# Attention in a hybrid diffusion step: a unit's products with the values ahead of the next unit's transposes

## Chip, cores and metric

One core of one Trainium2 chip runs the whole step in one launch. The metric is the device time of one execution in microseconds (us), as the median of several runs.

## What is computed

Two trunk layers, each a mixer sub-layer (Hyena long convolution, Mamba-2 scan, windowed attention, merged by gates) and a feed-forward sub-layer. The change lies in the attention of the mixer, which for each block of 128 queries is:

```python
def attend(q, k, v, mask, sink):
    s = jnp.einsum('bqkgd,bskd->bkgqs', q.astype(F32), k.astype(F32)) * (HEAD_DIM ** -0.5)
    if mask is not None:
        s = jnp.where(mask, s, -jnp.inf)
    sk = sink.astype(F32)[None, :, :, None, None]
    m = jnp.maximum(jnp.max(s, axis=-1, keepdims=True), sk)
    e = jnp.exp(s - m)
    prob = e / (jnp.sum(e, axis=-1, keepdims=True) + jnp.exp(sk - m))
    o = jnp.einsum('bkgqs,bskd->bqkgd', prob, v.astype(F32))
    return o.astype(q.dtype)
```

There are 128 context tokens, which read only themselves, and 512 latent tokens, which read 128 cached context keys and the keys within 128 positions. There are 8 query heads and 2 key/value heads of 64.

## The kernel before

Tokens are cut into 5 tiles of 128: tile 0 is the context, tiles 1 to 4 the latents. The attention works in 20 units (UNITS, L970): unit n is query tile b = n // 4 and head pair t = n % 4, that is one query head of each of the two key/value groups. Tile 0 has one key tile, tiles 1 and 4 three (the cached context and two of the band), tiles 2 and 3 four. So units 0 to 3 have one key tile, 4 to 7 three, 8 to 15 four and 16 to 19 three.

Each engine runs its own written-out list of instructions in order and waits on semaphores that count what another engine has done. A unit passes through these steps:

- TensorE, scores(n) (L1296 to 1309): the queries times the keys into an accumulator slot; one matmul a group for one key tile (L1302), two for more (L1305, L1306).
- VectorE, softmax_max(n) (L1849): mask and maximum of both groups into one of three buffers, S_sb[n % 3] (L1857).
- ScalarE, exps(n) (L2172): the exponentials of both groups, in place (L2179). It also waits for GpSimd, which writes the sink's column (L2428) once the transposes of unit n-3 have read that buffer.
- VectorE, softmax_scale(n) (L1861): the reciprocal of the sums (L1865) and the scaling by it (L1868).
- TensorE, turn_probs(n) (L1347): the scaled probabilities are transposed, one 128x128 block per group and key tile (L1353), into a slot.
- ScalarE, probs_turned(n) (L2235): the copy of that slot into PT_sb[n % 3] (L2242).
- TensorE, values(n) (L1357): the values times the transposed probabilities, one matmul per key tile and group (L1365).
- VectorE, attended(n) (L1871): the copy of the result out of its slot (L1874).

The order on each engine sets who waits. TensorE's round n is scores(n), turn_probs(n-2), values(n-3). VectorE's is softmax_max(n), softmax_scale(n-1), attended(n-3):

```python
                for n in range(2, len(UNITS) + 3):
                    if n < len(UNITS):
                        softmax_max(n)
                    if n <= len(UNITS):
                        softmax_scale(n - 1)
                    if n >= 3:
                        attended(n - 3)
```

ScalarE's is exps(n), probs_turned(n-2). The accumulator memory is cut into four slots, which take() (L593) hands out in turn: a group that takes a slot waits until the reader of the group four takes earlier (VectorE, "V", or ScalarE, "S") has finished. So the order of the groups on TensorE also says which reader a group waits for. Behind the loop TensorE goes on with the dense products of the gates (L669).

The kernel runs this loop twice, once in each layer.

Of the kernel before, what the change touches and what calls it, by code (L numbers as in the profile page):

```python
# [256 lines left out]
def programs(nc, A, O, env):  # L257
# [128 lines left out]
    mix = tiled(arena, DFT_AT, 8)  # L386

    A_WIDTH = [T * nf for _, nf in FPARTS]
    a_hi = [tiled(arena_parts, 0, nf) for _, nf in FPARTS]
    a_lo = [tiled(arena_parts, T * nf, nf) for _, nf in FPARTS]  # L390
    ffn_gate = [arena[:, a:a + T] for a in (18944, 19584, 15360, 16000)]
    PARTS_AT = {"z": (5120, 7168), "up0": (12800, 14848), "up1": (2560, 16896)}
# [200 lines left out]
    def take(pe, *name, reuse=None):  # L593

        key = Tn.key(*name[1:])
        s = order[0] if reuse is None else [u and u[1] for u in uses].index(reuse)
        if uses[s]:
            engine, old = uses[s]
            if engine == "V":
                pe.wait_ge(vector_done, Vc.at(old))  # L600
            else:
                pe.wait_ge(scalar_done, Sc.at(old))
        uses[s] = name[0], key
        order.remove(s)
        order.append(s)
        Tn.named[("slot",) + key] = s
        return s
# [364 lines left out]
    def key_tiles(b):  # L972

        return [0] if b == 0 else [-1] + list(range(max(1, b - 1), min(NT, b + 2)))
# [4 lines left out]
    with nc.Block() as block:  # L979

        @block.tensor
        def _(pe):
# [48 lines left out]
            for l in range(DEPTH):  # L1031
# [264 lines left out]
                def scores(n):  # L1296
                    b, t = UNITS[n]
                    s = take(pe, "V", "max", n)
                    for g in range(2):
                        q = qT[t][64 * g:64 * g + 64, b * P:(b + 1) * P]  # L1300
                        if b == 0:
                            m = pe.matmul(slot(s)[:, 512 * g:512 * g + 128], q, kT[64 * g:64 * g + 64, 0:P], start=True, stop=True)  # L1302
                        else:
                            lo, hi = max(1, b - 1), min(NT, b + 2)
                            pe.matmul(slot(s)[:, 512 * g:512 * g + 128], q, kcT[64 * g:64 * g + 64, :], start=True, stop=True)  # L1305
                            m = pe.matmul(slot(s)[:, 512 * g + 128:512 * g + 128 + (hi - lo) * P], q,  # L1306
                                          kT[64 * g:64 * g + 64, lo * P:hi * P], start=True, stop=True)
                    Tn(m.then_inc(tensor_done, 1), "scores", n)
# [38 lines left out]
                def turn_probs(n):  # L1347
                    b, t = UNITS[n]
                    pe.wait_ge(vector_done, Vc["probs", n])
                    s = take(pe, "S", "PT", n)  # L1350
                    for g in range(2):
                        for j in range(n_keys(b)):
                            m = pe.transpose(slot(s)[:, 512 * g + 128 * j:512 * g + 128 * (j + 1)],  # L1353
                                             S_sb[n % 3][:, g, 128 * j:128 * (j + 1)], K("ident"))
                    Tn(m.then_inc(tensor_done, 1), "PT", n)

                def values(n):  # L1357
                    b, t = UNITS[n]
                    pe.wait_ge(scalar_done, Sc["PT", n])
                    s = take(pe, "V", "att", n)  # L1360
                    kt = key_tiles(b)
                    for j, c in enumerate(kt):
                        v = v_ctx if c < 0 else v_att[:, c, :]
                        for g in range(2):
                            m = pe.matmul(slot(s)[64 * g:64 * g + 64, 0:128], v[:, 64 * g:64 * g + 64],  # L1365
                                          PT_sb[n % 3][:, g, 128 * j:128 * (j + 1)], start=j == 0, stop=j == len(kt) - 1)
                    Tn(m.then_inc(tensor_done, 1), "att", n)

                for n in range(len(UNITS) + 3):
                    if n == 4:  # L1370
                        pe.wait_ge(vector_done, Vc["rope", 4])
                        pe.wait_ge(scalar_done, Sc["kcT"])
                    if 2 <= n < len(UNITS):
                        scores(n)
                    if 2 <= n < len(UNITS) + 2:
                        turn_probs(n - 2)
                    if n >= 3:
                        values(n - 3)

                for b in range(3):  # L1380
                    for oq in range(4):
# [1243 lines left out]
```

## Time and profile before

| what | value |
|---|---|
| median of 3 runs | 2614.75 us (2614.25 to 2619.32) |
| the profiled execution | 2623.04 us, of which its span from first to last instruction is 2621.2 us |
| TensorE's matmuls busy | 2530.2 us, 97% of the span |
| VectorE, ScalarE, GpSimd busy | 47%, 32%, 9% |
| attention loop, layer 0, first transpose to last values | 442.14 to 495.53 us, 53.39 us |
| the same, layer 1 | 1732.64 to 1786.97 us, 54.33 us |
| mean granted clock of TensorE | 0.984 of full speed |

PE is TensorE's matmuls and PEld its weight loads, DVE is VectorE, ACT ScalarE and POOL GpSimd. A row of the timeline merges instructions of one line that follow each other: when the first started, how long until the last one's end, and, in brackets, the idle time of that engine before it and whose work ended that. The ends of matmuls are modelled, so the start of the next group says better when one was through.

### The profile page before, as it was taken

What the parts mean: (1) busy time and instruction counts of PE and PEld (TensorE: products, weight loads), DVE (VectorE), ACT (ScalarE), POOL (GpSimd) and SP (SyncE); (2) the same over time, 40 slices, a digit from 0 to 9 for tenths busy, and PEclk for the clock granted to TensorE, in tenths of its full rate; (3) what the DMA queues carried; (4) which work ended last, traced back from release to release, by engine and by line L of the source; (5) the groups of instructions that cost most, each with busy time, mean ns of one, the idle gap of its engine ahead of it and who ended that gap; (6) DMA issues with size and microseconds to landing.
All of it is one profiled execution on the core that took longest, in us unless ns stands there. A gap on an engine that the chain in (4) does not pass through costs nothing. (4 is left out here: it accounts for less than half of the span.)

```text
span 2621.2 us, 39110 instructions
## 1 busy us (share of the span) xinstructions
PE 2530.2 (97%) x17091; PEld 2291.3 (87%) x17091; DVE 1225.5 (47%) x1829; ACT 832.1 (32%) x1232; POOL 231.7 (9%) x182
## 2 busy tenths in 40 slices
PE   6989999999999999999999998999999999999997
PEld 4948757899998999999988686769999989999997
DVE  3687778623234322323367777784222352222225
ACT  4433222612235322121364332244222362211122
POOL 0031311001111000000001303200011200000000
PEclk8999999999999999999999999999999999999999
DMA  7331111133433232323214221012332321222221
GB/s 253 105 109 66 42 35 67 39 112 109 121 98 96 80 101 93 101 93 101 81 46 140 70 85 35 19 67 64 114 121 81 113 65 65 84 70 89 65 81 41
DMA packets 215200, 223.88 MB, mean 85 GB/s; under 512 B 29544, under 2 KB 205104, under 8 KB 214134
## 3 DMA queue, kind: packets, MB, share of 16 engines
q1 hardware_dynamic: 215030, 221.38, 26.8%
q8 instruction: 135, 2.21, 0.4%
q14 instruction: 35, 0.29, 0.0%
HBM read 212.71 MB, written 8.65 MB: 84 GB/s over the span
## 5 line engine op out<-in xcount | busy, mean ns | idle before, releaser
L669 PE MATMUL ps<-arena_parts,weights_parts 128*128 128x320 f32 x8768 | 1513.9, 310 | 1.5 <-DVE arena L1556 1.5
L669 PEld LDWEIGHTS ps<-arena_parts,weights_parts 128*128 128x128 f32 x8768 | 1340.0, 188 | 25.5 <-DVE modulation L1454 6.6
L549 DVE TENSOR_TENSOR weights_parts<-weights,weights_parts 128x2048 fp32r<-128x2048 f32 (+2 forms) x134 | 272.0, 2030 | 763.6 <-ACT weights_parts L541 763.6
L669 PE MATMUL ps<-normed_parts,weights_parts 128*128 128x320 f32 x2528 | 575.5, 309 | 0.0
L669 PEld LDWEIGHTS ps<-normed_parts,weights_parts 128*128 128x128 f32 x2528 | 424.6, 188 | 0.0
L541 ACT CAST weights_parts<-weights 128x2048 fp32r<-128x2048 f32 (+2 forms) x134 | 224.3, 1674 | 253.0 <-PE ps L669 145.9
L640 PE MATMUL ps<-arena_parts,weights_parts 128*128 128x320 f32 x768 | 123.2, 315 | 1.9 <-DVE arena_parts L1959 1.9
L2445 POOL TENSOR_TENSOR normed<-normed 128x320 f32<-128x320 f32 (+1 forms) x24 | 28.9, 1203 | 1037.4 <-ACT normed L2348 973.2
L640 PEld LDWEIGHTS ps<-arena_parts,weights_parts 128*128 128x128 f32 x768 | 114.7, 188 | 6.4 <-DVE arena_parts L1959 2.9
L1972 DVE TENSOR_TENSOR act<-arena,ps 128x640 f32<-128x640 f32 x40 | 32.8, 821 | 175.0 <-PE ps L669 175.0
L652 PE MATMUL ps<-arena_parts 128*128 128x320 f32 x448 | 95.8, 320 | 13.7 <-DVE arena_parts L804 9.5
L2331 ACT CAST arena_parts<-act 128x640 fp32r<-128x640 f32 x44 | 31.8, 727 | 238.5 <-DVE act L1972 237.3
L2273 ACT ACTIVATE arena<-ps 128x640 f32<-128x640 f32 x48 | 33.8, 704 | 220.4 <-PE ps L669 220.4
L2438 POOL TENSOR_TENSOR arena<-arena 128x640 f32<-128x640 f32 x32 | 53.8, 1682 | 505.4 <-DVE arena L1923 496.4
L1733 DVE TENSOR_TENSOR arena<-arena 128x512 f32<-128x512 f32 x112 | 93.9, 879 | 1.3
L652 PEld LDWEIGHTS ps<-arena_parts 128*128 128x128 f32 x448 | 74.5, 192 | 17.3 <-DVE arena_parts L804 10.5
L2326 ACT ACTIVATE arena<-ps 128x640 f32<-128x640 f32 x40 | 28.2, 706 | 188.1 <-PE ps L669 187.9
L2390 POOL TENSOR_TENSOR arena<-const,arena 128x1024 f32<-128x1024 f32 x20 | 45.5, 2282 | 314.2 <-ACT weights L2087 252.6
L2179 ACT ACTIVATE arena<-arena 128x385 f32<-128x385 f32 (+2 forms) x80 | 48.7, 610 | 71.6 <-DVE arena L1857 71.3
L1191 PE MATMUL ps<-arena,residual 128*128 128x512 f32 x160 | 69.6, 592 | 0.0
L1991 DVE TENSOR_TENSOR arena<-arena,ps 128x640 f32<-128x640 f32 x32 | 26.3, 822 | 86.6 <-PE ps L669 86.6
L1191 PEld LDWEIGHTS ps<-arena,residual 128*128 128x128 f32 x160 | 30.3, 190 | 37.3 <-issue 35.9
(281 smaller groups left out, 2636.9 us busy)
## 6 DMA issues: line engine op xcount, KB each, us to landing
weights<-in_w_in_dram SPq DMA_DIRECT2D x48, 1024.0 KB, 5.4
weights<-in_ada_w_dram SPq DMA_DIRECT2D x40, 1024.0 KB, 6.5
weights<-in_ffn_w_gate_dram SPq DMA_DIRECT2D x22, 1024.0 KB, 5.4
weights<-in_ffn_w_up_dram SPq DMA_DIRECT2D x22, 1024.0 KB, 5.4
weights<-in_ffn_w_down_dram SPq DMA_DIRECT2D x24, 768.0 KB, 4.2
weights<-in_w_out_dram SPq DMA_DIRECT2D x8, 1024.0 KB, 5.0
residual_dram<-residual SPq DMA_DIRECT2D x2, 2560.0 KB, 12.0
residual<-residual_dram SPq DMA_DIRECT2D x2, 2560.0 KB, 9.4
```

The source lines that it names most:

```text
L541: Sc(sc.copy(part_view(m, 0), raw_view(n)).then_inc(scalar_done, 1), "hi", m)
L549: Vc(dve.tensor_tensor(part_view(m, 1), raw_view(n), part_view(m, 0).bitcast(F32), ALU.subtract) .then_inc(vector_done, 1), "part", m)
L640: m = pe.matmul(dst, a[:, k, at:at + P], x[k][:, lo:hi], start=k == 0 and i == 0, stop=k == n - 1 and i == 2)
L652: m = pe.matmul(dst, a[:, k, at:at + P], x[k][:, lo:hi], start=k == 0 and i == 0, stop=k == KD - 1 and i == 2)
L669: m = pe.matmul(tokens(s)[0:cols, lo:hi], a[:, k, oc], x[k][:, lo:hi], start=k == 0 and i == 0, stop=k == n - 1 and i == 2)
L1191: m = pe.matmul(slot(s)[:, at:at + 512], K(kind + "_fwd", table, table + P), rhs[:, 1 + abs(r), :], start=r == residues[0], stop=r == resi ...
L1733: Vc(dve.tensor_tensor(out, a, b, how).then_inc(vector_done, 1), *name)
L1972: Vc(dve.tensor_tensor(act[f % 2], ffn_gate[f % 4], tokens(used("fup", f)), ALU.mult) .then_inc(vector_done, 1), "fup", f)
L2179: Sc(sc.activation(with_sink, with_sink, ACT.Exp, scale=-1.0, bias=stat[:, n, g:g + 1], accum_out=stat[:, n, 2 + g:3 + g]).then_inc(scalar ...
L2273: Sc(sc.activation(sig[g % 3], tokens(used("gate", oq, b, o)), ACT.Sigmoid) .then_inc(scalar_done, 1), "gate", oq, b, o)
L2390: Gp(pool.tensor_tensor(dA_tri[:, r, :].rearrange("p (h n) -> p h n", h=HEADS), tri, d, ALU.mult) .then_inc(pool_done, 1), "dA_tri", c, r)
L2438: Gp(pool.tensor_tensor(merged[:, m, :], merged[:, m, :], part[i % 2], ALU.add).then_inc(pool_done, 1), "added", i)
```

## The change

In each round TensorE issues the values of unit n-3 before the transposes of unit n-2, in place of after them. The lists of the other engines stay as they are. The slots are handed out in the new order, so the groups also change which earlier reader they wait for.

```diff
                     if 2 <= n < len(UNITS):
                         scores(n)
+                    if n >= 3:
+                        values(n - 3)
                     if 2 <= n < len(UNITS) + 2:
                         turn_probs(n - 2)
-                    if n >= 3:
-                        values(n - 3)
```

## Rows read from the trace of the kernel before

**Rows 1.** Windows, both loops: stretch, length; PE, PEld, DVE, ACT, POOL busy; clock; DMA.
```profile
442.14:495.53 53.39, 50.54 (x493) 35.26 (x493) 41.96 (x148) 38.43 (x94) 3.19 (x17) 0.97 0.16 55
1732.64:1786.97 54.33, 51.85 (x493) 35.96 (x493) 42.07 (x148) 38.44 (x94) 3.19 (x17) 0.94 0.15 53
```
**Rows 2.** Waits in layer 0's loop: who waited for whom, us, times, longest.
```profile
PEld ps L1365 <- ACT arena L2242: 4.3, 14, 0.6
...
PE ps L1353 <- DVE arena L1868: 3.0, 4, 1.7
...
PE ps L1365 <- ACT arena L2242: 1.2, 4, 0.4
```
**Rows 3.** Timeline of layer 0, one round of units with four key tiles.
```profile
467.76 1.09 PE L1353 MATMUL ps<-const,arena 128*128 128x128 f32 x8
467.88 0.75 DVE L1857 CUSTOM_DVE_ANT_0 arena<-ps,const,sinks 128x512 f32<-128x512 f32 x1 [0.72 <-PE ps L1306]
...
468.78 1.09 PE L1365 MATMUL ps<-arena 128*64 128x128 f32 x16
...
469.35 0.73 ACT L2179 ACTIVATE arena<-arena 128x513 f32<-128x513 f32 x1 [0.93 <-DVE arena L1857]
...
469.80 0.50 PE L1305 MATMUL ps<-arena,act 64*128 64x128 f32 x4
...
470.23 0.28 DVE L1874 COPY arena<-ps 128x128 f32<-128x128 f32 x1
...
470.78 0.99 ACT L2242 COPY arena<-ps 128x1024 f32<-128x1024 f32 x1
...
470.88 1.09 PE L1353 MATMUL ps<-const,arena 128*128 128x128 f32 x8
...
471.91 1.09 PE L1365 MATMUL ps<-arena 128*64 128x128 f32 x16
```
**Rows 4.** Timeline of layer 0, units with three key tiles.
```profile
452.87 0.78 ACT L2242 COPY arena<-ps 128x768 f32<-128x768 f32 x1
...
453.79 0.88 PE L1365 MATMUL ps<-arena 128*64 128x128 f32 x12 [0.38 <-ACT arena L2242]
...
485.23 0.50 PE L1305 MATMUL ps<-arena 64*128 64x128 f32 x4
...
486.09 0.87 PE L1353 MATMUL ps<-const,arena 128*128 128x128 f32 x6
486.22 0.62 DVE L1857 CUSTOM_DVE_ANT_0 arena<-ps,const,sinks 128x384 f32<-128x384 f32 x1 [0.58 <-PE ps L1306]
...
486.90 1.09 PE L1365 MATMUL ps<-arena 128*64 128x128 f32 x16
...
487.42 0.62 ACT L2179 ACTIVATE arena<-arena 128x385 f32<-128x385 f32 x1 [0.70 <-DVE arena L1857]
...
488.63 0.78 ACT L2242 COPY arena<-ps 128x768 f32<-128x768 f32 x1
```
**Rows 5.** Timeline of TensorE, start and end of layer 0's loop.
```profile
443.27 0.44 PE L1353 MATMUL ps<-const,arena 128*128 128x128 f32 x2 [0.28 <-DVE arena L1868]
443.85 0.44 PE L1365 MATMUL ps<-arena 128*64 128x128 f32 x4
444.21 0.63 PE L1305 MATMUL ps<-arena,act 64*128 64x128 f32 x4
...
451.24 0.44 PE L1365 MATMUL ps<-arena 128*64 128x128 f32 x4
...
492.15 0.88 PE L1365 MATMUL ps<-arena 128*64 128x128 f32 x12 [0.29 <-ACT arena L2242]
...
495.53 0.56 PE L669 MATMUL ps<-arena_parts,weights_parts 128*128 128x320 f32 x2
```
**Rows 6.** Windows around the first fall of the clock in the loop.
```profile
440.00:444.00 4.00, 1.86 (x14) 1.07 (x16) 3.86 (x22) 3.06 (x13) 0.38 (x2) 1.00 0.99 410
444.00:448.00 4.00, 4.00 (x26) 2.33 (x24) 2.55 (x11) 1.98 (x8) 0.19 (x1) 0.57 0.96 347
```

## Prediction

> **What bounds the kernel now.** I read the windows of the attention loop first, then its waits, then one round of it in the timeline. The two windows hold the loop of layer 0 and that of layer 1 with the same counts of instructions; in both TensorE is busy some 95% of the time, VectorE 79% and ScalarE 72% [rows 1]. So TensorE sets the pace, and the 51 to 52 us of the loop that it works can't be shortened by an order. What an order can change is who waits. The waits say how near that is: in layer 0 the matmuls of the values waited four times, 1.2 us in all, for ScalarE's copy of the turned probabilities, and their weight loads 14 times, so that copy comes just in time in most rounds; the transposes waited four times for VectorE's scaling, 3.0 us, of which 1.7 is one wait at the very start [rows 2].
>
> In the timeline I call unit n's scores S(n), its transposes P(n), its products with the values A(n). TensorE now runs S(n), P(n-2), A(n-3). In a round of units with four key tiles it has no gap: P 467.76, A 468.78, S 469.80, P 470.88, A 471.91, that is 1.03 for P, 1.02 for A, 1.08 for S, 3.13 a round [rows 3]. Beside it runs a chain over the other engines: the S that ended at 467.76 lets VectorE's mask and maximum start at 467.88 (0.12), ScalarE's exponentials start at 469.35 (1.47 later), ScalarE's copy follows at 470.78 (1.43), and the values start at 471.91 (1.13). These are 4.15 us from the end of S(n) to the start of A(n-2), because ScalarE takes exps(n) ahead of the copy of PT(n-2). In that time TensorE does P, A, S, P: 4.16 us. The chain just fits.
>
> **The change part by part.** No instruction is added or removed. A(n-3) now stands between S(n) and P(n-2). Three things follow.
>
> First, the values lose cover. From the end of S(n) to the start of A(n-2) TensorE now has only A(n-3), P(n-2) and S(n+1), 1.02 + 1.03 + 1.08 = 3.13 us, against a chain still 4.15 long, for the orders of VectorE and ScalarE are unchanged. (P(n-2) itself ends 2.05 us and one wait after S(n), in time for the copy, which the exponentials hold up until 3.02.) What is queued behind the waiting A is P and the next S, so the next maximum is late too. A closed path sets the pace: A(m), P(m+1), S(m+4), then maximum and exponentials of unit m+4, the copy of unit m+2, A(m+2). It covers two rounds. With four key tiles it takes 1.02 + 1.03 + 1.08 + 3.02 + 1.13 = 7.28 us, where two rounds now take 6.25: half a microsecond more a round.
>
> Not all units have four tiles: units 0 to 3 have one, 4 to 7 and 16 to 19 three, 8 to 15 four. With three, S takes 0.86 (485.23 to 486.09) and P 0.81 (to 486.90); the head of the chain takes 0.13 (to 486.22) + 1.20 (to 487.42) + 1.21 (to 488.63) = 2.54 us, and copy to values 0.92 (452.87 to 453.79) [rows 4]. A at three tiles I take as P, 0.81, as the two agree at four; A of one tile is 0.36 (443.85 to 444.21) [rows 5]. The path then goes:
> A(3) to A(5): 0.36 + 0.81 + 0.86 + 2.54 + 0.92 = 5.49.
> A(5) to A(7): 0.81 + 0.81 + 1.08 + 3.02 + 0.92 = 6.64.
> A(7) to A(9): 0.81 + 1.03 + 1.08 + 3.02 + 1.13 = 7.07.
> A(9) to A(11) and to A(13): 7.28 each.
> A(13) to A(15): 1.02 + 1.03 + 0.86 + 2.54 + 1.13 = 6.58.
> A(15) to A(17): 1.02 + 0.81 + 0.86 + 2.54 + 0.92 = 6.15.
> Together 46.49 us. Now A(3) starts at 451.24 and A(17) at 492.15, 40.91 us [rows 5]. That is 5.58 more.
>
> Second, the tail. Without further scores the order is A(17), P(18), A(18), P(19), A(19): each transpose is followed at once by the values that need its copy. A, P, 0.12 to the copy (taken as from S to VectorE) and 0.92 to the values are 0.81 + 0.81 + 0.12 + 0.92 = 2.66; twice that and the last A are 6.13 us. Now it is 492.15 to 495.53, 3.38. That is 2.75 more.
>
> Third, the start. P(1) now runs at 443.27; behind A(0), which can't be earlier than its copy, it starts at 444.21 and pushes S(4), now at 444.21, by its own length [rows 5]. The delay of A(3) is bounded by 0, since nothing ahead of it gets earlier, and by the 0.94 that P(1) loses. I take 0.4, near the 0.36 of one P, because the later rounds hang on S(4) and S(5).
>
> **The accumulator slots.** Four are handed out in turn, so moved groups wait for other readers: P(n-2) for VectorE's copy of A(n-4) in place of a maximum, S(n) for the copy of PT(n-4), A(n-3) for the maximum of n-1. A(n-4) has waited for that copy already, and that maximum ends 1.59 us after S(n-1), three groups before A(n-3). VectorE's copy of a finished A ends 2.63 us after its maximum started (467.88 to 470.23 and 0.28) [rows 3], 2.75 after S(n-1), and P(n-2) comes four groups, at least 4.15 us, after S(n-1). Cover of 1.4 us, so I cost it at nothing; without cover it is that 0.28 a round, 20 rounds, some 5.6 us a layer. GpSimd's sink column waits for P(n-3), which now ends as S(n) starts; its 0.19 us lie under S(n) and the maximum. No DMA is issued in the loop by the moved step, and SP's queue is not passed.
>
> **The clock.** The low stretch at the loop's start stays: 440 to 444 us had TensorE busy 1.86 of 4 us, at full clock (2.4 GHz), and the next 4 us were granted 0.57, mostly the 1.2 GHz level [rows 6]. There A(0) was waiting already and the change makes this start no denser. Later in the loop the pauses would be half a microsecond on average, about one where one round of two takes both, with TensorE busy 3.13 of 3.64 us, 86%. That lies between the 95% of now and the 47% of 440 to 444, so the rows bound it from both sides: no fall, or falls as at 444. I take no fall, since 86 is nearer to 95. The Trainium skill speaks against this in "TensorE: Matmul & The Clock Gate", section "A second HAM failure mode: psum-queue depth-cycling": short pauses between groups of matmuls, if frequent, make the clock swing between its levels. By that rule the sum would be the price of the second rival below; by the rows of now it is what follows.
>
> **The sum.** A layer loses 0.4 + 5.58 + 2.75 = 8.73 us, both 17.5. Behind the loop TensorE goes straight on to the gates' dense products at 495.53, so nothing there gives it back. The profiled execution took 2623.04 us (its span 2621.2) and would take 2640.5. It lies 8.3 us above the median of the three runs shown, 2614.75; the loop's loss is the same in each, so I predict 2632.2 us, 0.67% slower.
>
> **The rivals.** (a) No change: the copy is not late, and the transposes' waits go. For it: P now has 4.15 us of cover for VectorE's scaling, and 1.3 of the 3.0 us of those waits, the ones after the start, may vanish: 2.6 us in both layers, 2612.2 us. It decides from where the chain is under 3.13 us in place of 4.15; against it stand the 14 just-in-time weight loads with a whole P more of cover. Chance 0.10.
> (b) The clock falls within the loop too. A stretch like 444 to 448 loses 0.43 of 4 us, 1.7; in layer 1 the loop's mean clock of 0.94 over 54.33 us makes 3.3. One to three such falls a layer on top of the 17.5 add 5 to 13 us in all: 2637 to 2645. For it: pauses in nearly every round; against it: layer 0's mean of 0.97 leaves out 1.6 of 53.39 us, no more than 444 to 448 alone lost, so the other waits of the loop, 0.38 us ahead of 453.79 among them, made no fall. Chance 0.12.
> (c) Faster: other phases at the start keep the clock up there. That gives 0.03 of 53.39 and 0.06 of 54.33 us, 1.6 + 3.3, and with the 2.6 of (a) 7.5 us: 2607.2. It decides from where TensorE is busier in the first four rounds than now; it will wait longer there. Chance 0.03.
>
> **How the numbers follow.** The forecast holds 0.75. Its own range: 17.5 with the start at 0 or 0.94 is 16.7 to 18.5, and some 0.03 us of reading error in each of about 40 terms a layer, if all one way, makes it 2629.8 to 2635.6 around 2632.2 or a little more. The range for 8 in 10 reaches up into (b) by its middle and down by as much as half a slot wait or a shorter chain may change: 2626 to 2641; it leaves out (a), (c) and half of (b), 0.19. The measurement can't tell less than 0.2%, 5.2 us. Slower by more is the forecast and (b), 0.87; within it (a), 0.10; faster (c), 0.03.
>
> **What will show it.** In the loop's windows TensorE's span grows from 53.4 to about 62 us with the same busy time. Idle of TensorE before the values, released by ScalarE's copy, grows from 1.2 us to about 10 a layer in some 15 waits; the transposes' waits on scaling fall to the first one. Two rounds of four tiles take 7.3 us. The tail from A(17) takes 6.1 us. The forecast is wrong if the rounds stay at 3.13 us (then the chain is not what I read), if idle stands before the transposes (a slot or the scaling is late), or if the granted clock falls behind 455 us.

## The result, and the profile after

The changed kernel took 2632.12 us (median of 5 runs, 2630.1 to 2639.44), the one before 2617.55 us beside it (5 runs). The ratio is 1.0066, 95% interval 1.0046 to 1.0087: 0.66% slower, where 0.67% was forecast. Executions of either kernel scatter by 8 to 9 us, so the loops of the profile say more than the medians. That the median lies 0.1 us from the forecast 2632.2 is luck: the median of the kernel before rose from 2614.75 to 2617.55 us with two more runs, the difference is 14.6 us with an interval of about 12 to 23, and 17.5 were forecast. Windows of the changed kernel, both loops from the first transpose to the gates (columns as in [rows 1]):

```profile
438.36:499.94 61.58, 50.82 (x493) 34.92 (x493) 41.90 (x148) 38.79 (x94) 3.90 (x17) 0.97 0.13 47
1731.67:1793.99 62.32, 52.28 (x493) 35.82 (x493) 41.88 (x148) 38.90 (x94) 4.05 (x17) 0.95 0.13 47
```

TensorE works as long as before, 50.8 us in layer 0, but in 61.58 us in place of 53.39; layer 1 goes from 54.33 to 62.32 [rows 1]. That is 8.19 + 7.99 = 16.18 us. The waits of layer 0's loop in the changed kernel:

```profile
POOL arena L2428 <- PE ps L1353: 51.0, 17, 4.0
PEld ps L1365 <- ACT arena L2242: 19.3, 19, 1.7
...
PE ps L1365 <- ACT arena L2242: 10.7, 15, 1.3
ACT arena L2242 <- PE ps L1353: 4.0, 4, 1.8
...
PE ps L1353 <- DVE arena L1868: 1.7, 1, 1.7
```

The products with the values (L1365) now wait 15 times, 10.7 us, for ScalarE's copy (L2242), where it was four times and 1.2 us [rows 2]. The transposes (L1353) wait for VectorE's scaling once, 1.7 us at the very start, where it was four times and 3.0 us. GpSimd's 51 us ahead of the sink column are as harmless as its 45 us were: nothing on the path waits for it. The timeline of the changed kernel, two rounds of four key tiles, rows of the closed path and the wait between them:

```profile
467.06 1.09 PE L1365 MATMUL ps<-arena 128*64 128x128 f32 x16
...
468.08 1.09 PE L1353 MATMUL ps<-const,arena 128*128 128x128 f32 x8
...
469.11 0.50 PE L1305 MATMUL ps<-arena,act 64*128 64x128 f32 x4
...
470.31 0.75 DVE L1857 CUSTOM_DVE_ANT_0 arena<-ps,const,sinks 128x512 f32<-128x512 f32 x1 [0.59 <-PE ps L1306]
...
471.03 1.09 PE L1365 MATMUL ps<-arena 128*64 128x128 f32 x16 [0.78 <-ACT arena L2242]
...
471.77 0.73 ACT L2179 ACTIVATE arena<-arena 128x513 f32<-128x513 f32 x1 [0.80 <-DVE arena L1857]
...
473.20 0.99 ACT L2242 COPY arena<-ps 128x1024 f32<-128x1024 f32 x1
...
474.25 0.85 PEld L1365 LDWEIGHTS ps<-arena 128*64 128x64 f32 x16 [0.64 <-ACT arena L2242]
474.25 1.09 PE L1365 MATMUL ps<-arena 128*64 128x128 f32 x16
```

Read it as A(9) 467.06, P(10) 468.08, S(13) 469.11, its maximum 470.31, its exponentials 471.77, the copy of PT(11) 473.20, A(11) 474.25: 7.19 us for two rounds that took 6.25 [rows 3]. A(10) at 471.03 belongs to the other of two such paths that run interlaced; here it takes the whole wait of the pair, 0.78, and A(11) hardly any. In the tail of layer 0 each of the last values waits for its own copy:

```profile
494.00 0.88 PE L1365 MATMUL ps<-arena 128*64 128x128 f32 x12 [1.32 <-ACT arena L2242]
494.80 0.88 PE L1353 MATMUL ps<-const,arena 128*128 128x128 f32 x6
496.57 0.88 PE L1365 MATMUL ps<-arena 128*64 128x128 f32 x12 [0.89 <-ACT arena L2242]
...
499.13 0.88 PE L1365 MATMUL ps<-arena 128*64 128x128 f32 x12 [0.89 <-ACT arena L2242]
499.94 0.56 PE L669 MATMUL ps<-arena_parts,weights_parts 128*128 128x320 f32 x2
```

From A(17) to the gates it is 5.94 us, where it was 3.38 [rows 5].

The two profiled spans differ by 7.6 us only (2628.8 and 2621.2). The other 8.6 of the loops' 16.18 us were made up outside of them, where the program is the same: the loop of layer 0 began 3.78 us earlier, and the clock had been higher in the first 80 us. Windows of the kernel before, then of the changed one:

```profile
0.00:40.00 40.00, 26.36 (x152) 17.50 (x156) 7.25 (x15) 12.67 (x26) 0.20 (x4) 0.94 0.95 329
40.00:80.00 40.00, 31.88 (x188) 28.78 (x185) 21.93 (x42) 27.52 (x50) 0.00 (x0) 0.77 0.29 86
```
```profile
0.00:40.00 40.00, 26.89 (x161) 18.23 (x164) 7.64 (x15) 12.97 (x26) 0.20 (x4) 1.00 0.94 330
40.00:80.00 40.00, 31.48 (x204) 30.82 (x197) 21.92 (x41) 27.52 (x50) 0.00 (x0) 0.87 0.29 85
```

Between the loops another 5.38 us fell away: for the same instructions the matmuls were busy 1205.3 us in place of 1210.3, and the last 132 us ahead of layer 1's loop had a mean clock of 0.97 in place of 0.95. Behind the second loop it was 0.58 us more. The changed kernel's own runs show the same: three at 2630 to 2632 us had a mean clock of 0.989, two at 2638.5 and 2639.4 had 0.984, the 0.984 of the profile before. At that clock the two kernels stand 16 us apart (2639.0 and 2623.04), as the loops say.

### The profile page after: what moved, and what is told of

It is laid out like the page before. It is cut to its first block and busy times, and to the rows that moved or that the text cites. A ratio compares the mean times of both kernels' runs of the same rounds, so it can differ in the third digit from the quotient of the medians.

```text
span 2628.8 us, 39110 instructions
## 1 busy us (share of the span) xinstructions
PE 2523.0 (96%) x17091; PEld 2286.5 (87%) x17091; DVE 1224.4 (47%) x1829; ACT 833.2 (32%) x1232; POOL 231.1 (9%) x182
```

## The experiments

**1. ScalarE's copy first, in the changed order.** If ScalarE holds the copy up behind the next exponentials, turning the two round must give most of the loss back.

```diff
                 for n in range(1, len(UNITS) + 2):
-                    if n < len(UNITS):
-                        exps(n)
                     if n >= 2:
                         probs_turned(n - 2)
+                    if n < len(UNITS):
+                        exps(n)
```

> The changed order on TensorE, with ScalarE's order turned: the copy of the transposed probabilities of unit n-2 ahead of the exponentials of unit n. My theory: the values wait because ScalarE holds the copy up behind the next exponentials. Then the path of two rounds is gone and a shorter one of one round remains, A, P, copy, A: 1.02 + 1.03 + 0.12 + 1.13 = 3.30 us a round at four key tiles (3.64 with the change, 3.13 before), 2.7 at three. A(3) to A(17) takes about 42.0 us (46.3 with the change, 40.9 before), the layer-0 loop about 57.3 us (61.6 and 53.4), the whole about 8.6 us less than the change. Rival, the accumulator slots: they are as in the change, so the loop stays at 61.6 us. Rival, the order of the two kinds of product on TensorE itself costs: it stays as well.

Measured: 2619.89 us (10 runs), ratio to before 1.0004 (0.9996 to 1.0013): the time is that of before again. It is a sum of parts, as the loops show. Windows of both loops, then the timeline of a round:

```profile
442.96:496.46 53.50, 49.21 (x492) 34.25 (x492) 41.98 (x148) 38.97 (x94) 4.68 (x17) 1.00 0.15 54
1730.02:1784.76 54.74, 50.67 (x493) 34.86 (x493) 42.08 (x148) 38.87 (x94) 4.68 (x17) 0.97 0.15 55
```
```profile
465.84 1.09 PE L1365 MATMUL ps<-arena 128*64 128x128 f32 x16
...
466.87 1.09 PE L1353 MATMUL ps<-const,arena 128*128 128x128 f32 x8
...
467.89 0.50 PE L1305 MATMUL ps<-arena,act 64*128 64x128 f32 x4
468.00 1.01 ACT L2242 COPY arena<-ps 128x1024 f32<-128x1024 f32 x1 [0.79 <-PE ps L1353]
...
469.06 0.85 PEld L1365 LDWEIGHTS ps<-arena 128*64 128x64 f32 x16 [0.64 <-ACT arena L2242]
469.06 1.09 PE L1365 MATMUL ps<-arena 128*64 128x128 f32 x16
```

ScalarE's copy no longer stands behind exponentials, it waits for the transposes (0.79 us here); the path is A 465.84, P 466.87, copy 468.00, A 469.06, 3.22 us a round (3.30 expected). A(3) to A(17) took 41.63 us (42.0 expected; 40.91 before), the tail still 5.94 (3.38 before). The loop came out 3.8 us shorter than expected, and 3.4 of that lie in its start: from the first transpose to A(3) 5.93 us in layer 0 and 7.20 in layer 1, where the changed kernel took 9.34 and 9.81 and the kernel before 9.10 and 9.93. So this kernel still loses 0.7 us in the rounds and 2.6 in the tail of layer 0, and what it gains at the start pays for them. I had left the start as it was; but there too the copies of the first units stood behind exponentials, those of units with three times as many keys. In layer 0 the clock moreover stayed up (mean 1.00, 0.97 in layer 1), so a part of it may be the clock; how much is open. The slots and TensorE's order are those of the changed kernel, so neither rival makes the main part of the loss.

**2. ScalarE's copy first, in the order of before.** The same edit on the kernel before.

> The order of before on TensorE, with ScalarE's copy of unit n-2 ahead of the exponentials of unit n. My theory: the copy then ends about 2.2 us after the transposes of n-2 began, and TensorE has 2.1 us of other work behind them, so the waits of the values on the copy (1.2 us of TensorE in layer 0 before) vanish from the rounds of four tiles, and the exponentials, later by 0.6 us, still have two rounds until their transposes. The layer-0 loop goes from 53.4 to about 52.3 us, both layers 2 us, 2612 to 2616 us: no difference that the time can tell, only the loop. Rival: the delayed exponentials make the scaling and so the transposes late; then waits on VectorE's scaling appear in most rounds and the loop grows to 55 us or more.

Measured: 2611.11 us (7 runs), ratio 0.9973 (0.9963 to 0.9984). Windows:

```profile
442.01:493.62 51.61, 50.09 (x492) 34.95 (x493) 41.81 (x148) 38.95 (x94) 3.19 (x17) 0.97 0.16 56
1725.49:1777.10 51.61, 50.08 (x493) 35.02 (x493) 41.81 (x148) 38.95 (x94) 3.19 (x17) 0.97 0.16 56
```

Rounds of four tiles take 3.12 us and no matmul of the values waits for the copy any more; the transposes' waits on scaling stay at 3.1 us in four, so the later exponentials harm nothing. The loops are 1.78 and 2.72 us shorter than before, 4.5 in all and not the 2 that I expected: the weight loads' waits on the copy fell too, from 4.3 to 0.3 us in layer 0, and layer 1 of the profile before had a longer low stretch of the clock. This version beats both kernels. The time says 7.1 us (4.2 to 9.7); the loops' 4.5 lie within that. Beside it, experiment 1 shows what TensorE's changed order costs when the copy comes first in both: 1.89 and 3.13 us in the loops, 5.0 where the change cost 16.18, and 8.8 us in the medians. By the loops ScalarE's order is thus the larger part of the loss, though the medians leave room for less; the rest, 2.4 us a layer each in the rounds and in the tail less a gain at the start, stays with TensorE's order.

**3. The changed order with the old slots.** Each group waits for the reader that it waited for before the change.

```diff
+                    if 2 <= n < len(UNITS) + 2:
+                        s = take(pe, "S", "PT", n - 2)
                     if n >= 3:
                         values(n - 3)
                     if 2 <= n < len(UNITS) + 2:
-                        turn_probs(n - 2)
+                        turn_probs(n - 2, s)
```

> The changed order, but the accumulator slots handed out as before: the slot of P(n-2) is taken ahead of A(n-3), so each group waits for the same earlier reader as before the change. My theory: the slots cost nothing, the layer-0 loop stays at 61.6 us (within 0.4) and the time at that of the change, 2630 to 2640 us. Rival, the slot waits make the loss (P(n-2) waiting for VectorE's copy of A(n-4)): the loop falls by up to 5.6 us a layer, to 56 us, the whole by up to 11 us.

Measured: 2636.51 us (4 runs), ratio 1.0071 (1.0058 to 1.0084). The window of layer 0's loop, and a copy with the values behind it:

```profile
442.05:505.60 63.55, 53.79 (x493) 37.19 (x493) 41.80 (x148) 38.72 (x94) 3.33 (x17) 0.92 0.13 46
```
```profile
475.01 0.99 ACT L2243 COPY arena<-ps 128x1024 f32<-128x1024 f32 x1
...
476.14 1.09 PE L1364 MATMUL ps<-arena 128*64 128x128 f32 x16 [0.63 <-ACT arena L2243]
```

The old slots don't give the loss back; the rival falls. But the loop is 2.0 us longer than with the new slots, not within 0.4. From A(5) on the steps are the forecast ones within 0.05 us: 6.63, 7.06, 7.28, 7.28, 6.63 and 6.11 us, with 1.13 from copy to values. With the new slots that step is 1.05 and two rounds 7.19. Most of the 2.0 us, 1.7, stands ahead of A(5), where the mean clock was 0.69 against 0.89. Layer 1's loop took 63.75 us, also at a mean of 0.92; whether the slots have a part in the longer low stretch is open.

**4. Values ahead of the transposes, but one unit later.** The order of the two kinds stays; only the cover grows.

```diff
-                    if n >= 3:
-                        values(n - 3)
+                    if n >= 4:
+                        values(n - 4)
```

with the loops of TensorE and VectorE one round longer and attended(n - 4) in the same place.

> The values still stand ahead of the transposes, but those of unit n-4 in place of n-3, and VectorE's copy of the result is put one round later too. My theory: the values get a whole round more of cover (6.3 us from the end of S(n) to A(n-2) against a chain of 4.15), so the waits on the copy vanish and rounds of four tiles take 3.13 us. The layer-0 loop takes 52 to 53 us against 61.6 with the change and 53.4 before; the whole is that of before or up to 3 us less. Rival, that products with the values directly ahead of transposes cost by themselves (on TensorE or by the slots): rounds stay at 3.6 us, the loop at 60 us or more.

Measured: 2615.52 us (12 runs), ratio 0.9986 (0.9974 to 0.9998); layer 1's loop took 53.12 us. The window of layer 0's:

```profile
441.95:495.09 53.14, 52.78 (x493) 36.52 (x493) 41.81 (x148) 38.54 (x94) 4.86 (x17) 0.90 0.16 56
```

Rounds of four tiles take 3.12 us. So it isn't the order of the two kinds of product that costs, but that a unit's values stand too soon behind its transposes. The low stretch of the clock was longer here as well, a mean of 0.90 in both layers, and the loop is no longer than before all the same.

**5 and 7. The copy made twice, in the changed order and in the old one.** This adds 1.04 us to the suspected link at four key tiles (some 0.8 at three). What stands behind it on ScalarE moves back with it.

```diff
+                    Sc(sc.copy(PT_sb[n % 3][:, :, 0:w], src[:, :, 0:w]).then_inc(scalar_done, 1))
+                    sc.wait_ge(scalar_done, Sc.count)
                     Sc(sc.copy(PT_sb[n % 3][:, :, 0:w], src[:, :, 0:w]).then_inc(scalar_done, 1), "PT", n)
```

> The changed order, with ScalarE copying the transposed probabilities twice in a row (the second after the first has ended, about 0.8 us more at three key tiles and 1.09 at four). My theory: the copy stands on the path that closes the rounds, now A, P, copy, copy, A: 1.02 + 1.03 + 0.12 + 1.04 + 1.09 = 4.30 us a round at four tiles (3.6 with the change); A(3) to A(17) grows from 46.3 to about 55, the layer-0 loop from 61.6 to about 73. Rival, that the loss lies with TensorE's own order or its slots and the copy is beside the path: under 64 us.

> The order of before, with the copy made twice in the same way. My theory: the old order has no slack, its chain of 4.15 us just fits the 4.16 us of TensorE's work in its place. With 1.09 more the closed path of two rounds is chain, A, S: 5.24 + 1.02 + 1.08 = 7.34 us, 3.67 a round at four tiles, about what the change made of it; the layer-0 loop grows from 53.4 to about 62 us. Rival, that the copy has slack in the old order: 53 to 55 us.

Measured, one run each: 2659.55 us in the changed order, 2631.48 in the old one, 2616.19 for the kernel before beside them. Layer 0's loops, changed order and old order:

```profile
442.75:517.64 74.89, 53.66 (x492) 36.41 (x492) 42.37 (x148) 55.62 (x114) 3.40 (x17) 0.93 0.11 39
```
```profile
440.28:502.16 61.88, 51.02 (x493) 35.40 (x493) 42.55 (x148) 53.80 (x114) 3.19 (x17) 0.97 0.13 46
```

In the changed order rounds of four tiles take 4.26 us (4.30 expected), the loop 74.89 (about 73 expected). In the old order the loop grows to 61.88 us (62 expected; 61.80 in layer 1): one microsecond more in the chain costs the old order what the change cost. Two rounds of four tiles take 7.30 us (7.34 expected), 1.05 more than the 6.25 of before: the whole of the added copy. The old order had no slack there.

**6. The old order in the last three rounds only.** The rounds that still issue scores keep the changed order.

```diff
-                    if n >= 3:
+                    if 3 <= n < len(UNITS):
                         values(n - 3)
                     if 2 <= n < len(UNITS) + 2:
                         turn_probs(n - 2)
+                    if n >= len(UNITS):
+                        values(n - 3)
```

> The changed order in the rounds that still issue scores, the old order (transposes first) in the last three rounds. My theory: the tail from A(17) to the gates goes from 5.9 back to about 3.4 us and nothing else moves, so the layer-0 loop falls from 61.6 to about 59.0 us. Rival, that the rounds make the whole loss and the tail only ends a wait that would be there anyway: the loop stays at 61 to 62 us, with the wait ahead of P or of the gates' products in its place.

Measured, one run: 2630.91 us; the loops took 58.97 and 59.01 us, as expected, 2.61 less than the changed kernel in layer 0. A(17) to the gates is 3.38 us again. The window of layer 0's loop:

```profile
441.85:500.82 58.97, 50.80 (x493) 34.89 (x493) 41.88 (x148) 38.68 (x94) 3.88 (x17) 0.97 0.14 49
```

**8. The old order with the new slots.** This asks where the 0.08 us of experiment 3 come from.

```diff
+                    if n >= 3:
+                        s = take(pe, "V", "att", n - 3)
                     if 2 <= n < len(UNITS) + 2:
                         turn_probs(n - 2)
                     if n >= 3:
-                        values(n - 3)
+                        values(n - 3, s)
```

> The order of before, with the slots handed out as in the change: the slot of A(n-3) is taken ahead of P(n-2), so that the values' own slot was last read by VectorE's maximum and not by ScalarE's copy. With the change the copy-to-values step took 1.04 us at four tiles, and with the old slots 1.13. Theory: that 0.09 us is the second wait on ScalarE that the old slots add ahead of the values; then the same step here takes 1.04 us wherever the values wait, and the loop ends up to 1 us earlier than the 53.4 us of before. Rival: the 0.09 us comes from TensorE having stood idle for longer; then the step stays at 1.13 us and the loop at 53.4.

Measured, one run: 2620.95 us, which says nothing beside the scatter. The loops took 53.10 and 54.07 us, 0.3 less than before in each. A copy and the values that waited for it:

```profile
456.90 0.78 ACT L2243 COPY arena<-ps 128x768 f32<-128x768 f32 x1
...
457.73 0.88 PE L1364 MATMUL ps<-arena 128*64 128x128 f32 x12 [0.24 <-ACT arena L2243]
```

Copy to values is 0.83 us with three tiles, 0.92 before [rows 4], after a wait that is no longer than there (0.24 and 0.38). With four tiles it is 1.04 (1.13 before). So in the rounds the step goes with the slot, not with how long TensorE idled.

## Why the prediction was right

**The lost cover** was the mechanism: two rounds of four tiles took 7.19 us (7.28 forecast), experiments 1, 4 and 5 move the loop as the chain says when the copy is made earlier, the values later or the copy longer, and 7 shows that the old order just fitted.

**The terms of the sum.** From A(3) to A(17) 5.58 us were forecast; 46.30 - 40.91 = 5.39 were measured in layer 0 and 46.57 - 41.03 = 5.54 in layer 1. The tail: 2.75 forecast, 2.56 and 2.57 measured. The start: 0.4 forecast, 0.24 and -0.12 measured, for another reason than the forecast one (below). Together 8.73 forecast, 8.19 and 7.99 measured, 16.2 in place of 17.5 us.

**Where the sizes were off.** The step from copy to values was taken at 1.13 and 0.92 us from the trace of before; with the change it is 1.05 and 0.83. Twice that difference, 0.09, is the whole error of the tail. In the rounds experiments 3 and 8 lay it to the slots, which I had costed at nothing: they gave a little back. For the tail the trace of before had the smaller step already, 0.83 us ahead of the A(17) of [rows 5]; I took it from a round. The copy ahead of A(17), in the kernel before (two copies merged) and in the changed one, where A(17) starts at 494.00:

```profile
491.32 1.47 ACT L2242 COPY arena<-ps 128x768 f32<-128x768 f32 x2
```
```profile
493.17 0.78 ACT L2242 COPY arena<-ps 128x768 f32<-128x768 f32 x1
```

On the path the same gain is partly eaten by a case that I had set aside in brackets, a transpose that ends too late for its copy. It does so where one round takes both waits of a pair. The changed kernel at A(8) and A(9):

```profile
463.84 1.09 PE L1365 MATMUL ps<-arena 128*64 128x128 f32 x16 [1.09 <-ACT arena L2242]
...
464.86 1.09 PE L1353 MATMUL ps<-const,arena 128*128 128x128 f32 x8
...
465.99 1.01 ACT L2242 COPY arena<-ps 128x1024 f32<-128x1024 f32 x1 [0.20 <-PE ps L1353]
```

The copy waited 0.20 us for the transposes, and A(7) to A(9) took 7.28 us in place of 7.07.

**The start was near by luck.** I had bounded its delay from below by 0, since nothing ahead of A(3) gets earlier. But the transposes P(4) stood ahead of it, and the change puts them behind. In the kernel before, then in the changed one:

```profile
450.41 0.87 PE L1353 MATMUL ps<-const,arena 128*128 128x128 f32 x6 [0.46 <-DVE arena L1868]
```
```profile
440.07 0.44 PE L1365 MATMUL ps<-arena 128*64 128x128 f32 x4 [0.85 <-ACT arena L2242]
...
445.59 0.44 PE L1365 MATMUL ps<-arena 128*64 128x128 f32 x4 [0.77 <-ACT arena L2242]
...
447.70 0.44 PE L1365 MATMUL ps<-arena 128*64 128x128 f32 x4 [0.44 <-ACT arena L2242]
```

A(0), A(2) and A(3) wait 2.06 us for their copies in layer 0. Against that stand P(4), 0.83 us to the start of A(3), and 0.74 us of waits on scaling (0.28 ahead of P(1), 0.46 ahead of P(4)) that are gone from the stretch. This makes 0.49; 0.24 were measured, and what took the rest is open. In layer 1 the start became 0.12 us shorter, below the bound of 0 that I had set.

**Sums that don't come out.** The forecast's own range, 16.7 to 18.5 us with 1.2 us of reading error a layer, starts at 2629.0 us and not at 2629.8, and three falls of the clock a layer at the prices of rival (b) are 15 us and not 13. Neither moves the forecast.

**The rivals.** (a) no change: the values' waits exclude it, and the transposes' waits on scaling that it would have saved are down to the first one, as forecast. (b) the clock: the loops' mean clock is 0.97 and 0.95, against 0.97 and 0.94. Windows of the changed kernel around the start of its loop:

```profile
440.22:444.22 4.00, 4.00 (x25) 2.19 (x25) 2.04 (x9) 1.30 (x6) 0.38 (x2) 0.57 0.99 357
444.22:448.22 4.00, 2.79 (x27) 1.48 (x24) 3.61 (x14) 2.88 (x10) 0.19 (x1) 1.00 0.57 182
448.22:452.22 4.00, 3.25 (x34) 2.34 (x33) 3.48 (x14) 3.15 (x9) 0.38 (x1) 1.00 0.02 6
```

The low stretch at the start is the one that was there; after it TensorE was busy 2.79 and 3.25 of 4 us at full clock. From there to the end of the loop the clock did not fall, in layer 0 nor in layer 1:

```profile
444.22:499.94 55.72, 45.80 (x467) 32.07 (x463) 38.07 (x128) 35.89 (x82) 3.34 (x14) 1.00 0.05 15
1743.00:1793.99 50.99, 42.01 (x435) 29.76 (x431) 33.76 (x112) 32.69 (x72) 2.89 (x13) 1.00 0.00 1
```

The Trainium skill tells in "TensorE: Matmul & The Clock Gate", section "A second HAM failure mode: psum-queue depth-cycling", of a kernel whose frequent short pauses between groups of matmuls made the clock swing; that was not borne out here by 15 waits of up to 1.3 us in the 20 rounds of layer 0.

(c) faster: the loops grew, so it did not come; the start of layer 0's loop had a mean clock of 0.82, against 0.81.

## What to carry to other kernels

Before moving a step within a software pipeline, lay the chain over all engines beside the work that the moved step gives up as cover: here 4.15 us against 4.16 before and 3.13 after, and half of the difference came back as a wait in every round, because the path closes over two rounds. The order on the engine that does the evacuation counts as much as that on TensorE: with ScalarE's copy ahead of the exponentials both of TensorE's orders lose most of their waits on it (10.7 to 3.4 us in layer 0 in the changed order, 1.2 to none in the old one), and the old one becomes 0.27% faster than it was. The rounds at the end, which have no further work to lay between, pay in full and deserve their own order.

## What was not expected of the hardware

The step from the start of ScalarE's copy to the products that wait for it took 1.13 us in the rounds where the products' slot had last been read by that same copy, and 1.05 where VectorE had read it (0.92 and 0.83 with three tiles), in either order of TensorE. It isn't ScalarE as such: counted through take(), A(17) of the changed kernel has a slot that ScalarE's copy of unit 16 read last, and its step is 0.83. By the program the kernel waits twice for one and the same copy in the slow case; whether the second wait costs the 0.09 us was not tried by itself, and the last values of experiment 3 (0.88, 0.90 and 0.85 us) don't fall cleanly into either case. And the clock's fall at the start of the loop is not fixed: with experiment 1 the loop of layer 0 ran at a mean of 1.00, that of layer 1 at 0.97, with the same instructions, and with experiments 3 and 4 both loops ran at 0.92 and at 0.90.
